# Six slabs of the next output projection, instead of one, issued ahead of the result stores in the weight queue

### Which function is being tuned?

```python
def trunk_layer(x, c, ...):                      # one layer, DEPTH = 1
    sh1, sc1, g1, sh2, sc2, g2 = split(silu(c) @ w_ada + b_ada, 6)
    proj = (rms_norm(x, norm_mix_w) * (1 + sc1) + sh1) @ w_in      # 1024 -> 3600
    u, z, xbc, dt_raw = split(proj, ...)
    ya = pool_mixer(u, ...)                       # trailing means, 1024 wide
    yb = ssd_mixer(z, xbc, dt_raw, ...)           # Mamba-2 scan, 1024 wide
    x = x + g1 * (concatenate([ya, yb]) @ w_out)  # 2048 -> 1024
    h = rms_norm(x, norm_ffn_w) * (1 + sc2) + sh2
    x = x + g2 * (square(relu(h @ w_ff1 + b_ff1)) @ w_ff2 + b_ff2) # 1024 -> 4096 -> 1024
    return x, new_pool, new_conv, new_h
y = rms_norm(x, final_norm_w)                     # x: 16 x 4096 x 1024 and 32 x 16 x 1024
```

### What was edited?

`a_end` is the place of the first `wout` slab of tile t+1 in the list of slabs. Before, SyncE issued the slabs up to and with that one and then went to the result stores of tile t; the rest of the `wout` slabs followed at the head of the next pass of the loop (`slabs_to(a_in + 2)`). Now it issues the slabs up to and with the sixth of `wout` before the stores. The waits of each load, the buffers and all other programs are the same.

```diff
@@ sp_program, end of the loop over tiles
                     state_out(nxt, b)
                     if b < 3:
                         state_in(nxt, b + 1)
-            slabs_to(a_end + 1)
+            slabs_to(a_end + R)
             if nxt is not None and nxt.isp and nxt.last:
                 state_out(nxt, 3)
             for b in range(t.NB):
                 n = 4 * t.t + b
                 q.wait_ge(s("yst"), n + 1)
                 dst = y_p[...] if t.isp else y_s[:, :]
                 e.dma_start(out=dst, in_=xres[0:t.RQ, n % NX, :]).then_inc(s(f"y_out{n % NX}"), 16)
                 if b == 0 and nxt is not None and nxt.NB == 4:
                     x_load(nxt, 3)
```

### What does the profiler show before the change?

How to read it: one execution, slowest core, us unless ns; L and a number is a source line. 1 busy time by engine, 2 the same in 40 slices (tenths; PEclk the granted TensorE clock), 3 DMA queues, 4 the chain that set the end, 5 groups by cost and what they waited for, 6 DMA issues and landing times.

```text
span 4629.5 us, 65591 instructions; the slowest of 8 cores (4593.5 to 4629.5 us)
## 1 busy us (share of the span) xinstructions
PE 3890.1 (84%) x21416; PEld 1849.9 (40%) x21416; DVE 2011.7 (43%) x2927; ACT 1689.1 (36%) x3565; POOL 1015.1 (22%) x827
## 2 busy tenths in 40 slices
PE   0447598989989898989898998989898989899696
PEld 0013243434444343434344443434343434444343
DVE  0015354544544454545454454544454545444342
ACT  0013242534434343534253343434342524343332
POOL 4002130312213040313131221303130313113020
PEclk9777799999999999999999999999999999999797
DMA  9864434444343434343443434443434444343446
GB/s 132 171 220 88 132 123 149 141 139 141 114 166 135 159 123 161 133 144 124 145 150 126 163 117 164 142 155 128 151 124 150 139 140 144 133 139 112 140 163 225
DMA packets 176882, 664.94 MB, mean 144 GB/s; under 512 B 20454, under 2 KB 26982, under 8 KB 173686
## 3 DMA queue, kind: packets, MB, share of 16 engines
q1 hardware_dynamic: 174780, 633.98, 40.6%
q0 software_dynamic: 1776, 26.77, 4.6%
HBM read 647.83 MB, written 66.35 MB: 154 GB/s over the span
## 4 chain that ended last, share of the span: by engine, by line
PE 75%; DMA 7%; DVE 5%; ACT 5%; issue 4%; another core or an unknown queue 3%; SPq 1%; DVEq 0%; ACTq 0%
PE ps L314 30%; PE ps L560 19%; PE ps L527 8%; PE ps L341 5%; PE ps L366 4%; DMA sb_ring<-wout_b 3%; DVE ps L1055 2%; PE ps L276 2%; PE ps L296 1%; DMA sb_G<-w_ada_r 1%; PE ps L428 1%; PE ps L376 1%; DMA sb_xst<-xp 1%; ACT sb_xn L815 1%
## 5 line engine op out<-in xcount | busy, mean ns | idle before, releaser
L314 PE MATMUL ps<-sb_hTt,sb_ring 128*128 128x512 bf16 (+1 forms) x7072 | 1517.9, 371 | 50.0 <-ACT sb_G L668 25.4
L560 PE MATMUL ps<-sb_ring,sb_G 128*128 128x512 bf16 (+1 forms) x4160 | 970.9, 386 | 46.4 <-DVE sb_xres L1063 42.2
L314 PEld LDWEIGHTS ps<-sb_hTt,sb_ring 128*128 128x128 bf16 x7072 | 662.3, 99 | 810.2 <-issue 72.9
L527 PE MATMUL ps<-sb_ring,sb_catT 128*128 128x512 bf16 (+1 forms) x2080 | 500.5, 401 | 227.3 <-DMA sb_ring<-wout_b 208.7
L560 PEld LDWEIGHTS ps<-sb_ring,sb_G 128*128 128x128 bf16 (+1 forms) x4160 | 403.3, 99 | 533.5 <-issue 99.6
L1311 POOL TENSOR_TENSOR sb_G<-sb_G 128x512 bf16<-128x512 bf16 (+1 forms) x272 | 277.5, 1021 | 968.6 <-ACT sb_G L839 936.5
L839 ACT ACTIVATE sb_G<-ps,sb_vecs 128x512 bf16<-128x512 f32 (+1 forms) x544 | 347.5, 661 | 235.2 <-PE ps L314 231.1
L527 PEld LDWEIGHTS ps<-sb_ring,sb_catT 128*128 128x128 bf16 (+1 forms) x2080 | 207.6, 102 | 517.3 <-issue 316.2
L1297 POOL TENSOR_TENSOR sb_xres<-sb_xres,sb_gbb 128x1024 f32<-128x1024 f32 (+1 forms) x65 | 152.6, 2347 | 913.8 <-DVE sb_xn L902 855.0
L1091 DVE TENSOR_TENSOR sb_G<-sb_G 128x512 bf16<-128x512 bf16 (+1 forms) x272 | 202.7, 745 | 342.0 <-ACT sb_G L839 342.0
L668 ACT ACTIVATE sb_G<-ps 128x512 bf16<-128x512 f32 (+1 forms) x204 | 112.9, 582 | 557.7 <-PE ps L314 557.5
(11 more groups left out here) (137 smaller groups left out, 3994.4 us busy)
## 6 DMA issues: line engine op xcount, KB each, us to landing
sb_ring<-wff_b SPq DMA_DIRECT2D x544, 512.0 KB, 3.7
sb_ring<-win_b SPq DMA_DIRECT2D x238, 512.0 KB, 3.5
sb_ring<-wout_b SPq DMA_DIRECT2D x136, 512.0 KB, 8.3
sb_xst<-xp SPq DMA_DIRECT2D x64, 512.0 KB, 4.1
sb_xres<-xp SPq DMA_DIRECT2D x64, 512.0 KB, 5.3
y_p<-sb_xres SPq DMA_DIRECT2D x64, 512.0 KB, 5.9
sb_G<-w_ada_r SPq DMA_DIRECT2D x12, 2048.0 KB, 10.2
wff_b<-wff_r POOLq DMA_DIRECT2D x32, 512.0 KB, 42.9
```

Of the source, the lines that this page charges most:

```text
L314: ins = e.matmul(pt[:, 0:t.T], lhsT=wv[:, kc, jj * 128:(jj + 1) * 128], rhs=h[:, kc, 0:t.T], start=kc == 0, stop=kc == 7)
L527: ins = e.matmul(pt[0:t.RQ, :], lhsT=catT[:, kc, b * 128:b * 128 + t.RQ], rhs=wv[:, k4, :], start=kc == 0, stop=kc == 15)
L560: ins = e.matmul(pt[0:t.RQ, :], lhsT=aT[:, kc, b * 128:b * 128 + t.RQ], rhs=wv[:, k4, :], start=kc == 0, stop=kc == 31)
```

### How long did it take before?

| | before |
|---|---|
| median of 3 runs | 4641.03 us (4639.7 to 4647.16) |
| the profiled execution, its own time | 4631.08 us |
| its span (slowest core) | 4629.5 us |
| TensorE matmul busy | 3890.1 us, 84% |
| VectorE, ScalarE, GpSimd busy | 43%, 36%, 22% |
| DMA, mean busy share | ring queue 40.6%; 144 GB/s over the span |
| `wout` slab loads | x136, 512 KB each, 8.3 us to landing (median) |
| mean granted TensorE clock of the cores | 0.933 to 0.937 of full speed |

### Faster or slower?

New time over old: 0.9473, so faster.

The runs took 4396.2 to 4399.19 us (median 4398.14) against 4639.7 to 4647.16 us (median 4641.03) before: a ratio of 0.9473, with a 95% interval of 0.9451 to 0.9494, or about 243 us less. Executions in which the cores of a die show a lower granted clock throughout (one after the change took 4804.84 us, with four cores at 0.86 where the others had 0.957) are left out of all times here.

A forecast was written before the change was run, and what follows sets the result against it. TensorE was taken as bound by a load, waiting for wout slabs sent after the last result store. Waits of 205 us plus 25 us of clock, about 230 us, gave 4412 us, between 4388 and 4465 us.

The forecast's parts named there:

- The wait goes whole, 205 us: TensorE's waits for wout slabs at tile boundaries vanish with six slabs ahead: about 13 us at each of 16 boundaries, 205 us.
- The clock gives back 25 us: Matmuls behind each boundary wait run at a fuller clock: 1.5 to 2 us per boundary, 25 us in all.
- The stores are hardly later, and the seventh slab comes in time: At tile end, the sixth slab's wait ends before the first result; slab 7 lands near 2035 us, wanted about 2039 us.
- The forecast's way to no gain: Stores hold slab 7 and followers back; TensorE stops there 13 us or more, time stays near 4640 us; same 0.02.

### Why was the prediction right, and which term was too small?

The kernel took 4398 us where 4412 were predicted, within the range of 4388 to 4465 us. **The main cause is the order in SyncE's queue.** Before, seven slabs of the next output projection stood behind result stores that wait for the last normalization of the tile, and TensorE stood idle 12.5 to 14.0 us at each of 15 tile boundaries until the first of these slabs landed. With six slabs sent ahead of the stores, TensorE's waits for `wout` slabs fell from 208.7 to 9.1 us, and with them went a slow clock behind each wait, 38.3 us of matmul time in all. 199.6 + 38.3 = 237.9 us, and the profiled spans differ by 234.8 us. That the forecast came within 14 us is in part luck: it put the waits 5 us too high and the clock's gain 13 us too low, and these two misses partly cancel.

Step by step:

- *The wait goes whole, 205 us.* Right in size: 199.6 us. The count was off by one. The prediction took 16 boundaries; there are 15 waits of this kind, 196.8 us. The other two of the 17 were in the short sample tile, where 4 matmuls use up a slab, and 9.1 of their 11.9 us are still there.
- *It goes because the slabs come earlier, not because there is less traffic.* The bytes are the same. With three slabs ahead the boundary wait was 7.2 us and the kernel took 4527 us; with four, 2.4 to 5.7 us and 4464 us; with six, none and 4398 us. Five slabs ahead were not run. Each slab sent ahead puts off by 3.5 us, the time in which TensorE uses it, the moment at which TensorE needs the first slab behind the stores. With stores cut to 8 of 128 rows and the order kept, the waits of the whole run were 154.7 us instead of 208.7 us and the kernel took 4574 us: the bytes of the stores made about a quarter of the wait, the order the rest.
- *The clock gives back 25 us.* The mechanism was right, the term too small: 38.3 us. It was worked out at 1.5 to 2 us a boundary from a tile in which `wout` took 30.04 us; the mean over 14 tiles is 30.52 us before and 28.19 us after, 2.3 us. This tile was a quick one: the 14 lie between 29.73 and 31.35 us. Also, 25 us for 16 boundaries is the low end of the forecast's own 1.5 to 2 us, and its two rows, taken as they stand, give more than that: 16.61 us for 69 matmuls, where 69 at the rate of 48 in 10.00 us take 14.4 us, is 2.2 us a boundary, or some 36 us for 16.
- *What the clock follows.* With matmuls put into each wait of the kernel before until 2 to 5 us of it were left, the kernel took the same time as before (ratio 0.999): 2.0 us of matmul time were still lost in 13 of the 14 tiles read. With so many matmuls that no wait was left, the clock stayed at 1.00, and `wout` with its added matmuls took 43.5 us a tile; less some 15.6 us for the 72 added ones (an estimate from the 3.5 us of 16) that is 27.9 us, about the 28.2 us of the changed kernel, though the slabs came in the same burst. So the loss comes with a wait, and shrinks far less than the wait does: `wout` took a mean of 30.5 us a tile with waits of 13 us, 30.2 us with 7.2 us (three slabs ahead), 29.7 us with 3.8 us (four ahead), and 28.2 us with none. The Trainium skill, "TensorE: Matmul & The Clock Gate", section "HAM oscillation — how this bites in real kernels", says of a kernel with waits of about 3 to 5 us for transfers that each wait lets the clock be throttled again, so that the work behind it starts at the lower level. The traces agree: 0.50 in the wait, 0.91 after it, and 1.00 throughout once the wait is gone. One wait here, of 2.05 us, was shorter than those of that page, and the clock read 0.58 in the 4 us behind it.
- *The stores are hardly later, and the seventh slab comes in time.* Right in effect. In the tile read, SyncE came to the slabs behind the stores 11.2 us after the start of `wout`, and 9.6 us after it in the kernel before. The load of x behind the first store now waits longer for that store (SyncE's waits for result stores rose from 35.6 to 66.2 us in all). None of it reaches TensorE: the seventh slab, sent 11.2 us after the start of `wout`, landed 7.0 us later, at about 18 us, and TensorE came to it at about 22 us. The forecast had these 4 us of room too (2035 against 2039 us). The forecast's way to no gain, a stop at the seventh slab as long as the old one, would need a wait in the rows that is not there.

A part of the time stays open: the medians of the runs differ by 243 us and the profiled spans by 234.8 us. The kernel before was 10 us quicker in its profiled execution than in its median, and no row says why.

### What carries over to other kernels?

When one queue's program carries loads and stores, each wait in it is a wait of all that stands behind it: put loads whose buffers come free early ahead of stores that wait for the end of a stage. How many must go ahead can be worked out from two rows: the time until the first load behind the stores lands, over the time in which the engine uses up one buffer. Here the first load behind the stores landed 16.8 us after the start of `wout` (2034.5 - 2017.7) and TensorE takes 3.5 us a slab (60 matmuls in 13.11 us, 16 to a slab): 4.8, so five. Four still left a wait, six left none. Take away the last microseconds of a wait too: from four slabs to six the kernel gained 66 us, and its matmuls of `wout` alone took 21 us less.

### What had not been expected of the hardware

In the kernel before with 48 repeated matmuls put into each wait, TensorE's waits of 2.05 to 5.03 us cost 2.0 us of matmul time behind them in 13 of 14 tiles, nearly as much as those of 13 us (2.3 us). Whether a short one costs the clock differs from wait to wait: after one of 2.54 us the clock read 0.57 over the next 4 us, after one of 2.69 us in another tile of the same run 1.00, and after one of 2.54 us in the kernel with four slabs ahead 1.00 too, with 19 matmuls in the 4 us instead of 11. What decides it is not shown here. Nor need the fall lie in the wait: in the 2.54 us that ended in 0.57 the clock still read 1.00, while in a wait of 3.06 us it read 0.83.
